# Key matmuls in blocks of four tiles, a rearranged order of the weight queue, and residual tokens loaded through GpSimd's queue

### What is the reference?

```python
h = rms(x, g) * (1 + scale) + shift                     # modulated norm, D_MODEL = 1024
p, q, k, v, gp, gn = split(h @ w_in)                    # 512 | 512 | 512 | 512 | 1024 | 1024
q, k = rms(heads(q), q_g), rms(heads(k), k_g)           # 8 heads of 64
na = attend(q, k, v)            # context: dense, 256 keys; latent: 8x16 window + 512 cached keys, one softmax
pooled[g] = mean(p, window 2/4/8/16) - p                # centred, per channel group of 128
pool = (pooled[g] @ w_pool[g]) * s_pool                 # four linear maps of 128 x 128
x = x + ga * ((sigmoid(gp) * (pool @ w_pool_proj) + sigmoid(gn) * (na @ w_na_proj)) @ w_o)
h = rms(x, g2) * (1 + scale2) + shift2
u = conv3(h @ w_up) + conv_b;  a, g = split(u)          # D_FF = 2816
x = x + gf * ((silu(a) * g) @ w_down)
```

### What does the change do?

It reorders steps and loads. Arithmetic and sizes stay as they were, and the same bytes are loaded.

- In `_kv_plan` the keys of tiles 4 to 7 are made as those of 0 to 3 were: all four in one block, first the lower and then the upper half of the contraction, after all transposes of the second group. Values follow later.
- The pooling sums run in the order p0 p1 p2 s0 s1 s2 p3 s3 (`POOLS`), where all of the context (p) came before the latent tokens (s); one sum per step is placed in the second half of the context attention instead of one or two. The context gates B, D and the projections C of the first column block come before and between the four maps X. The maps are evicted from single banks.
- The division of the latent attention is cut into four steps (DV), placed after following attention steps.
- The weights `pn s 0` (the branch projections for latent tokens) are loaded into buffer 3 at a place in the middle of the merge of context tokens, and `o 0` (half of the output weights) into buffer 1 at its end, where `pn s 0` was.
- The residual tiles are issued by GpSimd: tiles 0 to 3 after `o 0` and around the gate weights `g s 0 1`, 4 to 7 after the second output chunk, 8 to 11 late in the stage. Before, SyncE issued 0 to 7 together at the end of the latent attention.
- `_late_plan` puts two column blocks of latent gates and projections ahead of the output projection. In the FFN one tile of the third column block comes earlier.
- Token tiles 6 and 7 are loaded after the value weights have landed.

```diff
@@ -69,15 +69,18 @@
-    out += [("K", 0), ("K", 1), ("KR", 0), ("K", 2), ("KR", 1), ("K", 3), ("N", 4), ("KR", 2), ("V", 0), ("N", 5), ("KR", 3), ("K3", 0), ("V", 1), ("N", 6), ("N", 7),
-            ("K3", 1), ("T", (1, 0)), ("V", 2), ("K3", 2), ("T", (1, 1)), ("V", 3), ("T", (1, 2)), ("K3", 3), ("T", (1, 3))]
-    out += [("K", 4), ("N", 8), ("KR", 4), ("V", 4), ("K", 5), ("N", 9), ("KR", 5), ("V", 5), ("K3", 4), ("K", 6), ("N", 10), ("KR", 6), ("V", 6),
-            ("K3", 5), ("T", (2, 0)), ("K", 7), ("N", 11), ("T", (2, 1)), ("KR", 7), ("V", 7), ("T", (2, 2)), ("K3", 6), ("T", (2, 3)), ("N", 12)]
+    for c in (0, 4):
+        out += [("K", c), ("K", c + 1), ("KR", c), ("K", c + 2), ("KR", c + 1), ("K", c + 3)]
+        if c == 0:
+            out += [("N", 4), ("KR", 2), ("V", 0), ("N", 5), ("KR", 3), ("K3", 0), ("V", 1), ("K3", 1), ("N", 6), ("V", 2), ("N", 7), ("V", 3), ("T", (1, 0)), ("T", (1, 1)),
+                    ("K3", 2), ("K3", 3), ("T", (1, 2)), ("T", (1, 3))]
+    out += [("N", 8), ("KR", 6), ("V", 4), ("N", 9), ("KR", 7), ("K3", 4), ("V", 5), ("N", 10), ("K3", 5), ("V", 6), ("K3", 6), ("T", (2, 0)), ("N", 11), ("T", (2, 1)),
+            ("V", 7), ("T", (2, 2)), ("K3", 7), ("T", (2, 3)), ("N", 12)]
     for g in (2, 3, 4):
         nxt = [("T", (g + 1, i)) for i in range(4)] if g < 4 else [None] * 4
         s = 3 * (g - 2)
         more = [("N", 14), ("N", 15), ("N", 16)] if g == 2 else [None] * 3
-        out += [("KS", (g, 0)), ("N", 13) if g == 2 else None, ("KS", (g, 1)), ("K3", 7) if g == 2 else None, more[0], ("R1", (g, 0)), nxt[0], ("VS", s), nxt[1], more[1],
+        out += [("KS", (g, 0)), ("N", 13) if g == 2 else None, ("KS", (g, 1)), more[0], ("R1", (g, 0)), nxt[0], ("VS", s), nxt[1], more[1],
@@ -87,11 +90,14 @@
+POOLS = [("p", 0), ("p", 1), ("p", 2), ("s", 0), ("s", 1), ("s", 2), ("p", 3), ("s", 3)]
+
+
 def _q_plan():
     out = []
     proj = [("PP", (g, t)) for g in range(4) for t in range(2)] + [("PS", g) for g in range(4)]
-    chain = [s for g in range(4) for s in _chain_plan("p", g)]
+    chain = [s for k in POOLS for s in _chain_plan(*k)]
@@ -114,9 +120,8 @@
-                n = 1 if j < 3 else 2
-                out += chain[:n]
-                chain = chain[n:]
+                out += chain[:1]
+                chain = chain[1:]
@@ -142,23 +147,20 @@
-    for g, (t, m) in enumerate([(0, "B"), (0, "D"), (1, "B"), (1, "D")]):
-        dense += pieces(m, 0, t) + [("X", g)]
-    for t in range(2):
-        dense += pieces("A", 0, t) + pieces("C", 0, t)
+    dense += pieces("B", 0, 0) + pieces("D", 0, 0) + pieces("C", 0, 0) + [("X", 0)] + pieces("B", 0, 1) + [("X", 1)] + pieces("D", 0, 1) + [("X", 2)] + pieces("C", 0, 1)
+    dense += [("X", 3)] + pieces("A", 0, 0) + pieces("A", 0, 1)
     for oc in range(1, 8):
         if oc in (2, 3):
             dense.append(("ROW", oc - 2))
         for t in range(2):
             dense += [s for m in "BDAC" for s in pieces(m, oc, t)]
-    loads = {("MD", (1, 1)): ("pn", "p", 1, 1), ("ROW", 0): ("g", "p", 1, 0, 4), ("ROW", 1): ("g", "p", 1, 1, 2), ("MD", (3, 1)): ("o", 0, 3),
-             ("MC", (3, 1)): ("o", 1, 0), ("MD", (5, 1)): ("g", "s", 0, 0, 4), ("MC", (7, 1)): ("pn", "s", 0, 1), ("MD", (7, 1)): ("g", "s", 0, 1, 2)}
+    loads = {("MD", (1, 1)): ("pn", "p", 1, 1), ("ROW", 0): ("g", "p", 1, 0, 4), ("ROW", 1): ("g", "p", 1, 1, 2), ("MD", (3, 1)): ("pn", "s", 0, 3),
+             ("MC", (3, 1)): ("o", 1, 0), ("MD", (5, 1)): ("g", "s", 0, 0, 4), ("MC", (7, 1)): ("o", 0, 1), }
     loads.update({("AS", (j, t, 8)): ("eb", j + 1, t) for j in range(3) for t in range(2)})
-    chain = chain + [s for g in range(4) for s in _chain_plan("s", g)]
     steps = [(j, t, k) for j in range(4) for t in range(2) for k in range(9)]
-    total = 0.96 * sum(COST[d[0]] for d in dense)
-    out, spent, av = [], 0, 0
+    total = 0.94 * sum(COST[d[0]] for d in dense)
+    out, spent, av, div = [], 0, 0, []
@@ -169,19 +171,26 @@
+            if steps[av][2] == 8:
+                div = [("DV", steps[av][0:2] + (n,)) for n in range(4)]
             av += 1
-    out += [("AV", k) for k in steps[av:]] + dense
-    return [r for s in out for r in ((s, ("U", loads[s])) if s in loads else (s,))]
+        out += div[:1]
+        div = div[1:]
+    out += [("AV", k) for k in steps[av:]]
+    div = [("DV", (3, 1, n)) for n in range(4)]
+    while dense or div:
+        out += dense[:3] + div[:1]
+        dense, div = dense[3:], div[1:]
+    return [r for s in out for r in ((s, ("U", loads[s])) if s in loads else (s,))] + [("U", ("res", 0)), ("U", ("res", 1)), ("U", ("g", "s", 0, 1, 2)), ("U", ("res", 2)), ("U", ("res", 3))]
 def _late_plan():
     S = lambda oc, names: [("S" + n, oc) for n in names]
-    out = S(0, "BD") + [("WO", 0), ("WO", 1), ("NQ", 0), ("WO", 2), ("NQ", 1), ("WO", 3), ("NQ", 2), ("WO", 4), ("NQ", 3)]
-    out += S(0, "AC") + [("T2", (0, 0)), ("NQ", 4)] + S(1, "BD") + [("U", "g10"), ("T2", (0, 1))] + S(1, "AC") + [("T2", (0, 2))] + S(2, "BD") + [("T2", (0, 3))] + S(2, "AC")
-    out += S(3, "BD") + [("U", "g11")] + S(3, "AC") + [("U", "pn1"), ("WO", 5)] + S(4, "BD") + [("WO", 6), ("NQ", 5), ("WO", 7), ("NQ", 6)] + S(4, "AC") + [("NQ", 7)]
-    out += S(5, "BD") + [("U", "up0")] + S(5, "AC") + S(6, "BDAC") + S(7, "BDAC")
+    out = S(0, "BDAC") + S(1, "BD") + [("U", "g10")] + S(1, "AC") + [("WO", 0), ("WO", 1)] + [("U", "res%d" % t) for t in range(4, 8)] + [("NQ", 0), ("WO", 2), ("NQ", 1), ("WO", 3), ("NQ", 2)] + S(2, "BD")
+    out += [("NQ", 3)] + S(2, "AC") + [("T2", (0, 0))] + S(3, "BD") + [("U", "g11"), ("T2", (0, 1))] + S(3, "AC") + [("U", "pn1"), ("T2", (0, 2)), ("WO", 4), ("T2", (0, 3)), ("WO", 5)]
+    out += S(4, "BD") + [("NQ", 4), ("WO", 6), ("NQ", 5)] + S(4, "AC") + [("WO", 7), ("NQ", 6)] + S(5, "BD") + [("U", "up0"), ("NQ", 7)] + [("U", "res%d" % t) for t in range(8, 12)] + S(5, "AC") + S(6, "BDAC") + S(7, "BDAC")
@@ -189,8 +198,8 @@
-           ("F", (0, 2)), ("F", (1, 2)), ("ROW", 0), ("ROW", 1)]
-    return out + [("F", (h, t)) for h in range(2, 22) for t in range(3)]
+           ("F", (2, 0)), ("F", (0, 2)), ("F", (1, 2)), ("ROW", 0), ("ROW", 1), ("F", (2, 1)), ("F", (2, 2))]
+    return out + [("F", (h, t)) for h in range(3, 22) for t in range(3)]
...
@@ -415,7 +423,16 @@
-        by_name = {"pn": pn_unit, "g": g_unit, "o": o_unit, "eb": eb_load}
+        def res_load(t):
+            dst, src = (xres_p[:, t, :], xp[t * 128:(t + 1) * 128, :]) if t < 8 else (xres_s[:, t - 8, :], xs[384 + (t - 8) * 128:512 + (t - 8) * 128, :])
+            if t == 0:
+                e.wait_ge(*at("AV.mm", (3, 1, 8)))
+            elif t == 8:
+                e.wait_ge(*at("M.C", (7, 1)))
+                e.wait_ge(*at("M.A", (7, 1)))
+            e.dma_start(out=dst, in_=src).then_inc(*dma("xr%d" % t))
+
+        by_name = {"pn": pn_unit, "g": g_unit, "o": o_unit, "eb": eb_load, "res": res_load}
...
@@ -437,11 +454,13 @@
-                    pn_unit("s", 1, 1)
+                    pn_unit("s", 1, 3)
+                elif k[:3] == "res":
+                    res_load(int(k[3:]))
                 else:
                     up_unit(int(k[2]))
             elif step == "WO":
-                e.wait_ge(*(at("xhalo") if k == 12 else at("x%d" % k, ("res", k))))
+                e.wait_ge(*(at("xhalo") if k == 12 else at("xr%d" % k)))
@@ -449,7 +468,7 @@
-        row_unit(1, 0, 3)
+        row_unit(1, 0, 1)
@@ -549,17 +568,13 @@
-                if c == 4:
-                    hT_ready(1)
-                if c >= 4:
-                    key_mm(c, 0)
-                    key_mm(c, 1)
-                elif c == 0:
+
+                if c % 4 == 0:
                     for half in range(2):
-                        e.wait_ge(*at("hT.act", (0, 2 * half)))
-                        e.wait_ge(*at("hT.dve", (0, 2 * half + 1)))
+                        e.wait_ge(*at("hT.act", (c // 4, 2 * half)))
+                        e.wait_ge(*at("hT.dve", (c // 4, 2 * half + 1)))
                         e.wait_ge(*at("k%d" % half))
-                        for cc in range(4):
+                        for cc in range(c, c + 4):
@@ -700,13 +715,10 @@
-                for t in range(2):
+                for t in range(4):
                     b = take("main", ("X", k, t), ("X.ev", (k, t)))
-                    e.matmul(ps[:, b, :], lhsT=poolw[:, k, :], rhs=pooled_p[:, k, t * 512:(t + 1) * 512], start=True, stop=True).then_inc(*inc("X.mm", (k, t)))
-                b = take("pair", ("X", k, 2), ("X.ev", (k, 2)))
-                for t in range(2):
-                    i = e.matmul(ps[:, b + t, 0:257], lhsT=poolw[:, k, :], rhs=pooled_s[:, k, t * 257:(t + 1) * 257], start=True, stop=True)
-                i.then_inc(*inc("X.mm", (k, 2)))
+                    src = pooled_p[:, k, t * 512:(t + 1) * 512] if t < 2 else pooled_s[:, k, (t - 2) * 257:(t - 1) * 257]
```

(66 more changed lines are left out.)

### Where does the old version spend its time?

How to read it: one execution, slowest core, us unless ns; L and a number is a source line. 1 busy time by engine, 2 the same in 40 slices (tenths; PEclk the granted TensorE clock), 3 DMA queues, 4 the chain that set the end, 5 groups by cost and what they waited for, 6 DMA issues and landing times.

```text
span 865.4 us, 14307 instructions; the slowest of 8 cores (849.9 to 865.4 us)
## 1 busy us (share of the span) xinstructions
PE 750.3 (87%) x4740; PEld 410.8 (47%) x4740; DVE 469.9 (54%) x700; ACT 369.2 (43%) x644; POOL 248.9 (29%) x244
## 2 busy tenths in 40 slices
PE   0267698997689999988598998999999999999997
PEld 0223354555234444443475545555556666544443
DVE  3035554347646655564234576988888888511111
ACT  4045464785454344423233463565656655300000
POOL 2023400231201110015123451544444344322332
PEclk9969999999699999999699999999999999999999
DMA  9999931497984895549285970683333332413111
GB/s 184 156 210 188 217 108 18 65 127 99 133 144 71 113 135 81 71 111 244 36 100 75 142 114 11 85 112 50 49 50 50 51 54 46 76 56 86 56 75 65
DMA packets 92954, 84.66 MB, mean 98 GB/s; under 512 B 7378, under 2 KB 84050, under 8 KB 92884
## 3 DMA queue, kind: packets, MB, share of 16 engines
q0 software_dynamic: 76064, 55.65, 48.1%
q1 hardware_dynamic: 16820, 28.10, 10.9%
HBM read 128.89 MB, written 10.49 MB: 161 GB/s over the span
## 4 chain that ended last, share of the span: by engine, by line
PE 69%; DMA 15%; DVE 4%; issue 4%; ACT 4%; POOL 2%; POOLq 0%; DVEq 0%; ACTq 0%; SPq 0%
PE ps L807 16%; PE ps L824 13%; PE ps L811 9%; PE ps L718 7%; DMA sb_ring<-w_np 6%; DMA sb_ring<-w_in 4%; PE ps L731 3%; DMA sb_xin<-xs 2%; PE ps L604 2%; PE ps L770 2%; DMA sb_ring<-w_mod 2%; PE ps L694 2%; PE ps L679 2%; PE ps L781 2%; PE ps L593 2%
## 5 line engine op out<-in xcount | busy, mean ns | idle before, releaser
L1015 DVE SCALAR_TENSOR_TENSOR sb_tab<-ps,sb_cvec,sb_tab 128x510 f32<-128x510 f32 (+1 forms) x264 | 196.6, 748 | 35.4 <-ACT sb_tab L999 17.0
L807 PE MATMUL ps<-sb_hT_p,sb_ring 128*128 128x512 bf16 x704 | 155.7, 379 | 0.8 <-DVE sb_tab L1015 0.8
L999 ACT ACTIVATE sb_tab<-ps,sb_cvec 128x512 f32<-128x512 f32 x132 | 102.3, 778 | 99.5 <-PE ps L807 62.0
L465 POOL TENSOR_TENSOR sb_actT<-sb_tab 128x512 bf16<-128x512 f32 x66 | 83.9, 1272 | 140.8 <-ACT sb_tab L980 140.8
L824 PE MATMUL ps<-sb_ring,sb_actT 128*128 128x512 bf16 x528 | 114.1, 379 | 0.0
L807 PEld LDWEIGHTS ps<-sb_hT_p,sb_ring 128*128 128x128 bf16 x704 | 68.7, 98 | 79.7 <-issue 1.3
L811 PE MATMUL ps<-sb_hT_s,sb_ring 128*128 128x258 bf16 x704 | 82.9, 276 | 3.9 <-DVE sb_hT_s L1012 3.1
L824 PEld LDWEIGHTS ps<-sb_ring,sb_actT 128*128 128x128 bf16 x528 | 51.7, 98 | 62.1
L811 PEld LDWEIGHTS ps<-sb_hT_s,sb_ring 128*128 128x128 bf16 x704 | 69.1, 98 | 18.6 <-issue 4.6
L924 ACT ACTIVATE sb_PT<-ps 128x514 bf16<-128x514 f32 (+1 forms) x72 | 44.2, 614 | 66.3 <-PE ps L679 66.1
L1007 DVE TENSOR_TENSOR sb_ybuf<-ps,sb_GF 128x512 f32<-128x512 f32 x24 | 16.6, 691 | 95.7 <-PE ps L824 95.7
(11 more groups left out here) (171 smaller groups left out, 1079.1 us busy)
## 6 DMA issues: line engine op xcount, KB each, us to landing
sb_ring<-w_mod POOLq DMA_DIRECT2D x12, 1024.0 KB, 19.4
sb_ring<-w_up POOLq DMA_DIRECT2D x22, 512.0 KB, 7.9
sb_ring<-w_in POOLq DMA_DIRECT2D x18, 512.0 KB, 11.6
sb_xin<-xs SPq DMA_DIRECT2D x9, 512.0 KB, 10.6
sb_xin<-xp SPq DMA_DIRECT2D x8, 512.0 KB, 9.7
sb_xres_p<-xp SPq DMA_DIRECT2D x8, 512.0 KB, 11.3
sb_ring<-w_down POOLq DMA_DIRECT2D x4, 1024.0 KB, 8.1
yp<-sb_ybuf SPq DMA_DIRECT2D x16, 256.0 KB, 2.0
```

Of the source, the lines that this page charges most:

```text
L465: e.tensor_tensor(out=dst, in0=tab[:, s, 0, :], in1=tab[:, s, 1, :], op=ALU.mult).then_inc(*inc("act.T", k))
L807: i = e.matmul(ps[:, b, :], lhsT=r[:, kc, o0:o0 + 128], rhs=hT_p[:, kc, t * 512:(t + 1) * 512], start=kc == 0, stop=kc == 7)
L999: e.activation(out=dst, in_=src, func=AF.Identity, scale=cvc[:, ch, 1:2], bias=cvc[:, ch, 3:4]).then_inc(*inc("cv.%s0" % nm, k))
L1015: return e.scalar_tensor_tensor(out=out, in0=a, scalar=s, in1=b, op0=op0, op1=op1)
```

### What were the times without the change?

| | |
|---|---|
| time, median of 3 runs | 865.22 us (863.04 to 868.1) |
| profiled execution, its own time | 866.91 us |
| its span on the slowest core (core 5) | 865.4 us |
| spans of the eight cores | 849.9 to 865.4 us |
| TensorE matmuls, busy | 750.3 us (87%) |
| VectorE, busy | 469.9 us (54%) |
| ScalarE, busy | 369.2 us (43%) |
| GpSimd, busy | 248.9 us (29%) |
| bytes read from and written to memory | 128.89 MB and 10.49 MB, 161 GB/s over the span |
| chain of waits, by engine | PE 69%, DMA 15%, DVE 4%, issue 4%, ACT 4%, POOL 2% |

### Faster or slower?

Run time stayed within half a per cent, down by 0.43%.

The changed kernel takes 862.42 us in the median, the kernel before 867.37 us in the same series of runs; the ratio is 0.9957, with a 95% interval of 0.994 to 0.9975. It is faster, by 0.4%: about 4 us, where 21 were forecast. The ratio and its interval leave out one slow execution of each, 969.08 us before and 906.55 us after; the latter has cores at a granted clock down to 0.906. The profiled execution took 863.65 us, its span on the slowest core, now core 6, is 862.1 us.

What follows compares the result with a forecast made beforehand. Prediction: where the change acts most, TensorE waits for weights; at the pooling maps it idles, with VectorE keeping the rest. Sum: -13 - 4 - 5 - 1 + 2 = -21 us, giving 844 us, range 831 to 860.

Steps and rivals of the forecast that it cites:

- weights for the latent branch projections: 390 to 480 us, around the output projection: earlier weight loads take back 13 us of idle time and 4 of clock.
- pooling: 210 to 240 us: interleaved sums, single-bank evictions and more work ahead of the first map return 5 us.
- first FFN tiles: Start of the FFN: the reordered first tiles return 1 us.
- keys: Key blocks: waiting for all four key tiles and delaying two token loads may cost 2 us.
- The strongest way to the other side: Output projection: residual loads in GpSimd's queue delay weights, stalls reappear, key stage loses some 6 us; 871 us; slower 0.06.

Runs made afterwards that it cites:

- the late part: Kernel before with only the changed late loads, residual tiles through GpSimd, latent gates ahead of the output projection, ring buffer and first FFN tile order: 856.5 us, ratio 0.987.

### Why was the prediction right in its direction and wrong in its size?

The forecast was 844 us, 21 us less, with a range of 831 to 860; the measured gain is about 4 us (862.42 us, ratio 0.9957, interval 0.994 to 0.9975). The forecast was a sum over stages: weights for the latent branch projections -17 us, pooling -5, first FFN tiles -1, keys +2.

**The main cause of the small gain is a term that the sum did not have: the query products take their PSUM banks in the order 2, 1, 0 instead of 0, 1, 2.** It cost 7.7 of the 10.3 us that the last two stages won. Put back in the changed kernel, this line alone brought the time to 854.67 us, inside the forecast range, a ratio of 0.9862 (0.9819 to 0.9905) to the kernel before; made alone in the kernel before, it cost 0.66% (ratio 1.0066, interval 1.0033 to 1.0098). The largest error among the terms that the sum did have is that of the weights, -17 us forecast and -6.0 measured in the mean of the cores.

**The banks: left out, +7.7 us (stage in all: +5.3).** Banks 0, 1 and 2 are handed round among the sixteen query products and then the four blocks of cached keys (CK); banks 0 to 3 go in the pairs (2,3), (0,1), (2,3), (0,1) to the four pooling products of the latent tokens (PS). CK and PS alternate in TensorE's program. With the turn 0, 1, 2 the last query product has bank 0 and the CK blocks 1, 2, 0, 1, so only the last PS needs a bank that the CK just before it has filled. With 2, 1, 0 the last query product has bank 2, which the first PS needs, and the CK blocks have 1, 0, 2, 1: the second, third and fourth PS all need the bank of the CK just ahead. The waits of PS show it: 3.6 us for the query eviction and 5.5 us in three waits for the evictions of cached keys, against 1.5 us in one wait before. From the first query product to the latent attention the mean of the cores went from 80.7 to 86.0 us; with the banks put back it was 78.3. So the banks cost 7.7 us there (6.6 when changed alone in the kernel before, 87.3 against 80.7), and other edits gave 2.4 back. Fewer pooling sums are worked off in this stage (9 steps of them instead of 13), which may be why; no run tested it. The prediction went through the steps and the loads and passed over a turn of three numbers, which neither the list of changes nor the cut of the diff above shows:

```diff
-                  Q=one(0, 1, 2), R=one(6), PP=one(3), PS=[(2, 3), (0, 1)], S=[(4, 5)], O1=one(7), O2=[(6, 7)],
+                  Q=one(2, 1, 0), R=one(6), PP=one(3), PS=[(2, 3), (0, 1)], S=[(4, 5)], O1=one(7), O2=[(6, 7)],
```

**Weights for the latent branch projections: right mechanism, wrong size (forecast -17 us for waits and clock, measured -6.0).** The forecast took 13 us of idle time and 4 us of low clock from 390 to 480 us on the slowest core. The wait was there and it went away: TensorE's waits for sb_ring<-w_np, 16.7 us on the slowest core before, are 0 on the slowest core after, and at most 1.5 us on any. Two things made the term too big. First, it was taken from the slowest core. On the eight cores these waits were 16.3, 11.6, 6.1, 9.4, 10.1, 16.7, 6.5 and 10.6 us, 10.9 in the mean; the stage around it took from 106.8 to 118.0 us before and 103.9 to 106.7 after, 6.0 less in the mean and 11.7 less on the core that was slowest before. The windows say the same: from slowest core to slowest core the idle time from 390 to 480 us fell from 19.0 to 10.8 us and what the clock cost from 6.6 to 3.1, together 11.7 us of the 17. Second, other waits grew where that one left: on the slowest cores of the two traces the listed waits of TensorE for other engines and DMAs from 382 to 500 us sum to 23.5 us before and 11.8 after, and without the weights they rise from 6.8 to 11.8, with 3.1 us for the second norm, which stood behind a residual tile that took 21.85 us on the chain. So some of the stall stayed, as the forecast said, but mostly as waits for VectorE and not for weights. That the late part is what gains was shown by putting it alone into the kernel before: 856.5 us, ratio 0.987 (0.9809 to 0.993). How much of the wait's disappearance is owed to the residual tiles' queue, and how much to the earlier issue of the weights, was not separated.

Why could the weights take 37.98 us? The prediction said: because eight residual tiles had been issued just before. There were twelve, 6 MB, all on SyncE's queue, since the four of the latent tokens were issued at the same point as the weights; and the load was itself the last of four of 512 KB that GpSimd issued between 380.26 and 383.5 us, 2 MB in one queue. The DMA view of the kernel before from 385 to 400 us shows how the two queues shared (packets, MB, share of 16 engines), and that from 375 to 400 us how long the four loads took (KB, median us to landing):

```profile
q1 hardware_dynamic: 1008, 3.65, 75.3%
q0 software_dynamic: 843, 0.43, 30.6%
...
sb_ring<-w_in POOLq DMA_DIRECT2D x2, 512.0 KB, 30.4
sb_ring<-w_pp POOLq DMA_DIRECT2D x1, 512.0 KB, 31.5
sb_ring<-w_np POOLq DMA_DIRECT2D x1, 512.0 KB, 38.0
```

SyncE's queue (q1) moved 8.5 times the bytes of GpSimd's (q0) in 1.2 times its packets: 3.6 KB a packet against 0.5 KB. The Trainium skill has the rule for it in "DMA: Bandwidth & Descriptors", section "Queues, rings and completion order": each DMA engine takes turns between the queues that have work for it, a packet at a time. The trace agrees: over the eight cores the two queues had 7682 and 7530 packets in this stretch, though on one core the second has from 0.8 to 1.3 times those of the first; the bytes differ on all of them. (Whether a packet of the profile is a packet of that rule, no run shows.) So a queue of short packets, as these weights are, got little beside one of long packets. The sharing is not all of it: by an estimate from this trace, the 8.4 MB of both queues at the 273 GB/s of this stretch take 31 us in whatever order. In the changed kernel the residual tiles stand in the same queue as the weights, one behind the other.

**The pooling stage: forecast -5 us, measured -0.1.** The forecast took the idle time of 210 to 240 us, 10.6 us, for the pooling sums and their maps. From the first product of the latent attention to the first latent gate the mean is 157.6 us before and 157.5 after. TensorE's waits in the first part were there again in another place: 9.5 us for the eviction of the first branch projection, which stands on VectorE behind pooling sums. With one sum per step instead of two in the last quarter of the context attention, 19 sums instead of 15 are left when the latent attention begins. With the products in their old order this wait vanished and 8.0 us for the sums took its place, the stage at 155.6 us. So the order of TensorE's products is not the bound. That it is the number of sums left fits both runs, but no run moved the sums back, so it stays inferred.

The idle time itself was read into the wrong place. On the core of the forecast the latent attention begins at 227.2 us and the first map at 234.5 us:

```profile
210.00:227.20 17.20, 10.55 (x108) 6.89 (x108) 10.48 (x20) 4.77 (x9) 4.07 (x5) 0.70 0.75 90
227.20:240.00 12.80, 8.81 (x30) 2.35 (x28) 10.36 (x24) 6.31 (x11) 0.70 (x1) 0.66 1.10 157
```

Of the 10.6 us, 6.7 lie ahead of the latent attention, in the stage of the query banks, and 4.0 behind its start, where TensorE waited 3.5 us for the pooling sums and 0.5 us for a map's eviction. The step that failed is the assumption that interleaved sums and more work ahead of the maps give time back while VectorE's program is what the maps wait for.

**The first FFN tiles: forecast -1 us, measured -4.3.** The forecast knew of the gain and put it at 1 us without reading the wait. TensorE waited 3.1 us for the last evictions of the second norm, and from 520 to 530 us it was busy for 6.50 us at a granted clock of 0.83; with one tile more ahead of the first latent tile the wait is gone and the clock is at 1.00 there, with TensorE busy for 8.98 of the 10 us when this is made alone, and for 9.64 in the changed kernel. With that new order alone in the kernel before, the stage took 238.6 us instead of 242.9, and the whole 0.9961 (0.9923 to 0.9999).

**The key stage: forecast +2 us, measured +2.5, the reason only half right.** The forecast named the wait for all four key tiles and the two delayed loads. The delayed loads are the cause, but not the two alone: the loads of token tiles 6 and 7 wait for the value weights, and the weights of queries, pooling and modulation wait for later value tiles (4 and 7, where they waited for 0, 2 and 4), which neither the list of changes nor the cut of the diff shows. On the slowest cores the DMA share from 80 to 90 us was 0.01, where it was 1.16 before, and the last token tile of the chain landed at 126.7 us instead of 110.8; there the stage is 8.2 us longer (155.5 against 147.3). With the old issue points of tokens and weights together and the key products still in blocks the first query product started at 143.8 us, instead of 148.2 after and 145.7 before. Over all eight kernels measured, the mean of the cores lies between 142.6 and 145.8 us in the five with the old issue points and between 147.5 and 149.6 in the three with the new ones. So the blocks cost nothing that these runs can show.

**The strongest way to the other side** said that the residual loads in GpSimd's queue would hold up gate weights and bring the stalls back, at 871 us. That did not come: no core of the changed kernel waited more than 1.5 us for weights in that stretch (4.0 us on two cores, with the late part alone in the kernel before). What there is of it is the residual tile of 21.85 us on the chain, with a wait of 3.1 us for the second norm behind it.

Together: +2.5 + 5.3 - 0.1 - 6.0 - 4.3 = -2.6 us in the mean of the cores, as much as the eight spans of the profiled executions fell in the mean (857.3 to 854.7). The metric is the slowest core, and it fell by 3.3 us between these executions (865.4 to 862.1 us of span) and by 0.43% over all of them.

### What carries over to other kernels?

Before a stall is turned into a forecast, read it on every core: the page shows the slowest one, and the others may have little more than a third of the wait, as here (6.1 and 16.7 us). When it is gone there, another core with another long stage can set the time. Treat a rotation of PSUM banks as a schedule of its own; write down who holds which bank at the seam between two rotations, because three swapped numbers cost here as much as a reordered load queue gave. And where the DMAs bound a stage, look for a stretch with a share near zero: a load that was made to wait in an in-order queue leaves a hole that is paid for at the end of the stage.

### What did the runs show of the hardware?

- The cost of a wait is more than its length. In the kernel before, the 16 matmuls of 257 columns behind the wait of 37.98 us took twice the time that the same 16 took soon after (chain of waits: start us, us, what):

```profile
421.06 3.60 PE ps L781 x16
...
436.58 1.77 PE ps L781 x16
```

  The granted clock was 0.50 from 421.0 to 424.6 us and 1.00 from 436.5 to 438.4 us, the two levels of 1.2 and 2.4 GHz: 16 x 257 columns in 3.60 and 1.77 us are 1.14 and 2.32 columns a ns. The Trainium skill tells of this in "TensorE: Matmul & The Clock Gate", Part 1: the default state is the throttled one, and activity releases it. The trace agrees, in that the group at 0.50 is the one right behind the idle time.
- With all eight cores in dense matmuls the granted clock stayed at 1.00 from 570 to 740 us in both traces, and 32 matmuls of 512 columns took 6.91 us, 216 ns each.
- Two queues with work for the same engines shared them by packets and not by bytes: 1008 packets with 3.65 MB on one, 843 with 0.43 MB on the other, in 15 us on the slowest core; 7682 and 7530 packets over the eight.
- The same loads made different cores wait for very different times, 6.1 to 16.7 us in one execution.
